# Turning the FFN input of an encoder block with fp32 products: the x part ahead, the projected row with a diagonal

### What is the reference?

```python
merged = gates[:, :, 0] * y_fox + gates[:, :, 1] * y_swa + gates[:, :, 2] * y_mem
x = x + rmsnorm(merged @ w_out[l], g_mix_post[l])      # rmsnorm(x, g) = x * rsqrt(mean(x*x) + EPS) * g
h = rmsnorm(x, g_ffn_pre[l])
a, c = jnp.split(h @ w_ffn_in[l], 2, axis=-1)
x = x + rmsnorm((jax.nn.silu(a) * c) @ w_ffn_out[l], g_ffn_post[l])
```

### What was edited?

Before, the sum x1 is made and multiplied by the gain, and the result is transposed. After, the turned input is the sum of two groups of fp32 products in the same PSUM bank: `x * g_ffn_pre` with the identity as the moving operand, issued ahead ("x_part"), and `projected row * g_mix_post * g_ffn_pre` with a diagonal matrix of the row's root factor. GpSimd makes `x * g_ffn_pre` and the product of the two gains at "attention_read". x1 itself, which the FFN's norm and the last residual need, is made on VectorE after the diagonal. Eight fp32 products of ones at "residual", whose result is not used, are left out.

```diff
-WARM_UP = (18, 8)
+WARM_UP = 18
...
+        for h in range(2):
+            self.add("x_part", h)
+        self.residual = ga, gb
         self.add("residual", ga, gb)
         for h in range(2):
             self.add("x1", h)
             self.turn(f"x1_{h}")
...
+    root_diag = ones
...
-    x1, x1g = term[:].rearrange("p a n -> p (a n)"), merged
+    x1, m_scaled = term[:].rearrange("p a n -> p (a n)"), merged
...
+    x_scaled_own = o[:].rearrange("p a n -> p (a n)")
...
         if name.startswith("x1_"):
-            return x1g_done, int(name[-1]) + 1
+            return rooted_diag, 1
... ScalarE
             elif kind == "m_square":
                 h, g, w = a
                 act.wait_ge(*used(w))
-                act.activation(x1g[:, HALF * h:HALF * (h + 1)], bank(g), ACT.Square,
+                act.activation(gate_bias[:, h, :], bank(g), ACT.Square,
                                accum_out=stat[:, h:h + 1]).then_inc(m_squared, 1)
... VectorE
+        def post_scaled(h, g):
+            cut = slice(HALF * h, HALF * (h + 1))
+            dve.tensor_tensor(x1[:, cut], bank(g), gains[:, 0, cut], ALU.mult).then_inc(acc_freed[g % ACC], 1)
...
                 dve.wait_ge(m_squared, h + 1)
-                dve.wait_ge(gains_loaded, 48)
+                dve.wait_ge(gains_merged, 1)
                 cut = slice(HALF * h, HALF * (h + 1))
-                dve.tensor_tensor(x1[:, cut], bank(g), gains[:, 0, cut], ALU.mult).then_inc(acc_freed[g % ACC], 1)
+                dve.tensor_tensor(m_scaled[:, cut], bank(g), gains[:, 1, cut], ALU.mult).then_inc(m_scaled_done, 1)
+                if h == 0:
+                    post_scaled(h, g)
             elif kind == "residual":
-                for g in a:
-                    dve.wait_ge(*freed(g))
+                ga, gb = a
                 dve.wait_ge(m_rooted, 1)
+                dve.tensor_scalar(root_diag[:], ident, stat[:, 4:5], None, ALU.mult).then_inc(rooted_diag, 1)
+                post_scaled(1, gb)
+                dve.wait_ge(*freed(ga))
                 dve.wait_ge(x_own_loaded, 16)
             elif kind == "x1":
                 h, = a
                 cut = slice(HALF * h, HALF * (h + 1))
+                if h == 1:
+                    dve.wait_ge(*freed(plan.residual[1]))
                 dve.scalar_tensor_tensor(out=x1[:, cut], in0=x1[:, cut], scalar=stat[:, 4:5], in1=x_own[:, cut],
                                          op0=ALU.mult, op1=ALU.add).then_inc(x1_done, 1)
-                dve.wait_ge(x1_done, h + 1)
-                dve.tensor_tensor(x1g[:, cut], x1[:, cut], gains[:, 1, cut], ALU.mult).then_inc(x1g_done, 1)
... GpSimd
+            elif kind == "attention_read":
+                pool.wait_ge(out_lo_done, 2)
+                pool.wait_ge(x_own_loaded, 16)
+                pool.wait_ge(gains_loaded, 48)
+                pool.tensor_tensor(x_scaled_own, x_own[:], gains[:, 1, :], ALU.mult).then_inc(x_scaled_ahead, 1)
+                pool.wait_ge(x_scaled_ahead, 1)
+                pool.tensor_tensor(gains[:, 1, :], gains[:, 0, :], gains[:, 1, :], ALU.mult).then_inc(gains_merged, 1)
... TensorE
-            if kind == "residual":
-                keep_clock(WARM_UP[1])
+            if kind == "x_part":
+                h, = a
+                n = plan.turn_of[f"x1_{h}"]
+                pe.wait_ge(turn_lo, n - 1)
+                pe.wait_ge(x_scaled_ahead, 1)
+                for i in range(4):
+                    at = P * (4 * h + i)
+                    pe.matmul(turn_ps[:, n % 2, P * i:P * (i + 1)], x_scaled_own[:, at:at + P], ident,
+                              start=(i == 0), stop=False, skip_group_check=True)
...
+                if name.startswith("x1_"):
+                    pe.wait_ge(m_scaled_done, int(name[-1]) + 1)
                 for i, source in enumerate(turn_source(name)):
-                    mm = pe.transpose(turn_ps[:, n % 2, P * i:P * (i + 1)], source, ident)
+                    out = turn_ps[:, n % 2, P * i:P * (i + 1)]
+                    if name.startswith("x1_"):
+                        mm = pe.matmul(out, source, root_diag[:], start=False, stop=True, skip_group_check=True)
+                    else:
+                        mm = pe.transpose(out, source, ident)
```

More of the change, by code:

```diff
@@ L569, in build_program @@
     m_squared, m_meaned, m_rooted = (sem(n) for n in ("m_squared", "m_meaned", "m_rooted"))
-    x1_done, x1g_done, x1_squared, x1_meaned, x1_rooted = (
-        sem(n) for n in ("x1_done", "x1g_done", "x1_squared", "x1_meaned", "x1_rooted"))
+    x1_done, x1_squared, x1_meaned, x1_rooted = (sem(n) for n in ("x1_done", "x1_squared", "x1_meaned", "x1_rooted"))
+    x_scaled_ahead, gains_merged, m_scaled_done, rooted_diag = (
+        sem(n) for n in ("x_scaled_ahead", "gains_merged", "m_scaled_done", "rooted_diag"))
     silued, y_half = sem("silued"), sem("y_half")
@@ L659, in turn_source @@
         if name.startswith("x1_"):
-            return [cut(x1g, 4 * int(name[-1]) + i) for i in range(4)]
+            return [cut(m_scaled, 4 * int(name[-1]) + i) for i in range(4)]
         if name.startswith("u"):
@@ L944, in _ @@
                 act.wait_ge(*used(w))
-                act.activation(x1g[:, HALF * h:HALF * (h + 1)], bank(g), ACT.Square,
+                act.activation(gate_bias[:, h, :], bank(g), ACT.Square,
                                accum_out=stat[:, h:h + 1]).then_inc(m_squared, 1)
             elif kind == "residual":
-                act.activation(silu[:, 0, 0:1], ones[:, 0:1], ACT.Silu)
+                act.activation(silu[:, 0, 0:1], minus_half[:], ACT.Silu)
             elif kind == "x1_square":
@@ L966, in _ @@
                 act.wait_ge(y_half, h + 1)
-                act.activation(x1g[:, HALF * h:HALF * (h + 1)], wide[:, h, :], ACT.Square,
+                act.activation(m_scaled[:, HALF * h:HALF * (h + 1)], wide[:, h, :], ACT.Square,
                                accum_out=stat[:, 10 + h:11 + h]).then_inc(y_squared, 1)
@@ L1444, in _ @@
         pe.wait_ge(ready, 1)
-        keep_clock(WARM_UP[0])
+        keep_clock(WARM_UP)
         for kind, *a in steps:
-            if kind == "residual":
-                keep_clock(WARM_UP[1])
+            if kind == "x_part":
[7 more added lines that the diff above has]
+                              start=(i == 0), stop=False, skip_group_check=True)
             elif kind == "v":
```

### What does the profiler show before the change?

The page is one execution under the profiler, slowest core; times in us unless marked ns, Lnnn a source line. Parts: engine busy times, 40 slices in busy tenths (PEclk is TensorE's granted clock), DMA queues, the critical chain, the costliest instruction groups (busy, mean ns, idle before and its releaser), DMA issues.

```text
span 389.6 us, 4847 instructions; the slowest of 8 cores (387.8 to 389.6 us)
## 1 busy us (share of the span) xinstructions
PE 363.7 (93%) x1734; PEld 292.9 (75%) x1734; DVE 301.3 (77%) x357; ACT 257.4 (66%) x364; POOL 54.9 (14%) x57
## 2 busy tenths in 40 slices
PE   6899999999998889999989999988779999999993
PEld 6688778888888679988867788766658888888872
DVE  3667524756777877877799999799869998899892
ACT  2587424746545767768866998576668767777771
POOL 2489200000050440000223000000210000000001
PEclk9899999999999989999999999999989999999998
DMA  8999510930341785356459999999999999999921
GB/s 229 334 322 334 181 56 0 294 85 0 108 163 54 216 274 186 136 177 223 140 144 336 176 270 294 290 338 341 331 309 323 339 332 336 299 337 342 324 100 54
DMA packets 25544, 88.91 MB, mean 228 GB/s; under 512 B 2984, under 2 KB 3240, under 8 KB 25512
## 3 DMA queue, kind: packets, MB, share of 16 engines
q1 hardware_dynamic: 23616, 84.42, 67.6%
q10 hardware_dynamic: 1904, 4.18, 4.1%
HBM read 88.06 MB, written 0.52 MB: 227 GB/s over the span
## 4 chain that ended last, share of the span: by engine, by line
PE 43%; DVE 29%; DMA 12%; ACT 8%; issue 6%; ACTq 0%; SPq 0%; DVEq 0%; POOLq 0%; POOL 0%
DVE w_lo L973 12%; DMA raw<-in_weights 8%; DMA raw_keys<-in_weights 5%; PE acc L1426 5%; PE acc L1432 5%; PE acc L387 5%; PE acc L389 5%; PE acc L388 5%; PE acc L1429 5%; PE turn_ps L1498 2%; DVE fk L1049 2%; ACT fk L829 2%; ACT w_hi L744 2%; PE wide L1408 2%; PE wide L1414 2%
## 5 line engine op out<-in xcount | busy, mean ns | idle before, releaser
L973 DVE TENSOR_TENSOR w_lo<-raw,w_hi 128x1024 fp32r<-128x1024 f32 x54 | 67.3, 1263 | 13.8 <-ACT w_hi L744 13.4
L973 DVE TENSOR_TENSOR w_lo<-raw_keys,w_hi 128x1024 fp32r<-128x1024 f32 x49 | 60.3, 1251 | 4.2 <-ACT w_hi L744 3.5
L744 ACT ACTIVATE w_hi<-raw 128x1024 fp32r<-128x1024 f32 x56 | 57.6, 1055 | 5.7 <-DMA raw<-in_weights 5.3
L744 ACT ACTIVATE w_hi<-raw_keys 128x1024 fp32r<-128x1024 f32 x50 | 51.6, 1055 | 3.0 <-DMA raw_keys<-in_weights 2.4
L387 PE MATMUL acc<-w_hi,xg 128*128 128x512 f32 (+1 forms) x80 | 30.8, 385 | 4.2 <-DVE w_lo L973 4.2
L389 PE MATMUL acc<-w_hi,xg 128*128 128x512 f32 (+1 forms) x80 | 30.5, 381 | 0.0
L388 PE MATMUL acc<-w_lo,xg 128*128 128x512 f32 (+1 forms) x80 | 30.4, 380 | 0.0
L973 DVE TENSOR_TENSOR w_lo<-raw_heads,w_hi 128x1024 fp32r<-128x1024 f32 x24 | 28.2, 1219 | 1.6 <-ACT w_hi L744 1.1
L1426 PE MATMUL acc<-w_hi,hT_hi 128*128 128x512 f32 x88 | 29.2, 413 | 0.0
L1432 PE MATMUL acc<-w_lo,hT_hi 128*128 128x512 f32 x88 | 28.1, 401 | 0.0
L1254 POOL TENSOR_SCALAR stat<-stat 128x1 f32<-128x1 f32 x3 | 2.9, 979 | 168.3 <-ACT merged L967 90.1
(11 more groups left out here) (229 smaller groups left out, 851.0 us busy)
## 6 DMA issues: line engine op xcount, KB each, us to landing
raw<-in_weights SPq DMA_DIRECT2D x56, 512.0 KB, 7.1
raw_keys<-in_weights SPq DMA_DIRECT2D x50, 512.0 KB, 18.6
raw_heads<-in_weights SPq DMA_DIRECT2D x24, 512.0 KB, 19.2
raw_tail<-in_weights SPq DMA_DIRECT2D x10, 512.0 KB, 19.1
raw<-in_x_rows SPq DMA_DIRECT2D x8, 512.0 KB, 12.9
x_in<-in_x_blocks SPq DMA_DIRECT2D x6, 512.0 KB, 12.4
gate_bias<-in_b_branch ACTq DMA_DIRECT2D x6, 256.0 KB, 11.1
x_in<-in_x_blocks SPq DMA_DIRECT2D x4, 256.0 KB, 9.0
```

Source lines behind the costliest of these rows:

```text
L744: act.activation(out, in_, ACT.Copy).then_inc(signal, 1)
L973: dve.tensor_tensor(out, whole, f32(high), ALU.subtract).then_inc(signal, 1)
```

### What were the times without the change?

| | us |
|---|---|
| time, median of 3 runs | 405.32 |
| lowest and highest run | 404.75, 406.29 |
| span of the profiled execution (core 4, the slowest) | 389.6 |
| spans of the 8 cores | 387.8 to 389.6 |
| TensorE busy | 363.7 (93%) |
| VectorE busy | 301.3 (77%) |
| ScalarE busy | 257.4 (66%) |
| GpSimd busy | 54.9 (14%) |
| moved by DMA | 88.91 MB, mean 228 GB/s |

### Did it help?

Faster: a run takes 1.1% less time than it did.

| | before | after |
|---|---|---|
| time, median of 20 runs each | 407.25 us | 401.53 us |
| lowest and highest run | 404.25, 424.54 | 399.66, 416.77 |
| ratio, 95% interval | | 0.9885 (0.9863 to 0.9908) |
| profiled execution, its time | | 404.51 us |
| spans of its 8 cores | 387.8 to 389.6 us | 394.7 to 402.6 us |

The kernel became faster by 1.15%, about 4.7 us. The ratio goes by the executions in the fast state alone, while the medians in the table, 5.7 us apart, take in all 20.

A forecast was written before the change was run, and what follows sets the result against it. It took a serial chain, with TensorE idle during VectorE's residual, to bound the changed stretch, and weight landings the end. Of TensorE's 4 to 5.5 us only 0.6 us would arrive: 405.3 - 0.6 = 404.7 us, range 403.2 to 405.9.

The forecast's parts named there:

- The step that failed: End of the FFN: last high split waits for its weights, leaving 0.7 us of slack, so about 0.6 us arrive.
- The rival that came true: Weight transfers: they have room that the DMA share hides, so 4 us arrive, 401.3 us; chance of faster 0.17.
- GpSimd's products: Ahead of the merge: two new 128x1024 products hold up VectorE; with late slow pairs together about +2 us.
- The chain itself: Root to first FFN product: only a 0.2 us diagonal precedes the eight products; FFN starts some 4.1 us earlier.
- The clock: TensorE around the FFN's start: shorter idle spares part of the low clock, another 1 us or so.
- TensorE's total of 4 to 5.5 us: TensorE alone: gain from the earlier FFN start plus the spared low clock, little of it expected to reach the end.
- the ways to slower: Late FFN waits lower the clock and GpSimd's products delay VectorE: together about +2 us, 407.5 us; chance of slower 0.10.
- six slow pairs of products: Late in the FFN: waits let the clock fall, so about six pairs cost 0.85 us and not 0.47 us.
- The waits of TensorE late in the FFN: Late in the FFN: the rest of TensorE's lead, beyond about 0.6 us, turns into waits.

The follow-up runs named there:

- the late turn: The kernel after, but TensorE starts each half of the turn only once x1 of that half is made; 397.73 us, ratio 1.007 to the kernel before.

### Why was the prediction wrong?

The prediction was 404.7 us with a range of 403.2 to 405.9, for a kernel before at 405.3: next to nothing. The measured ratio is 0.9885, about 4.7 us. Below, the way is the time from the end of the root (GpSimd's factor of the projected row) to TensorE's first FFN product; the FFN stage runs from that product to the last one; a split is ScalarE's and VectorE's making of the high and low part of a weight piece.

**The main cause of the outcome: TensorE goes from the root to the FFN without waiting for VectorE between the halves, and TensorE, not the weights, sets the FFN stage, so what is won there reaches the end.** At full clock the way went from 6.11 to 2.95 us. With nothing but waits for x1, half by half, put back into the changed kernel, the ratio to the kernel before was 1.007 (1.0022 to 1.0118), while the whole change on another chip of the same clock had 0.9929 (0.989 to 0.9968). On the very chip of the late turn, the change with half of each FFN weight piece had 0.992 (0.9877 to 0.9963).

The sum at full clock, in medians of the eight cores of one trace each (before, and the change on another occasion): the root ends 1.8 us later (279.4 to 281.3 us), the way is 3.2 us shorter, the stage 1.3 us shorter (97.2 to 95.9 us), and the last FFN product ends 2.6 us earlier (382.7 to 380.1 us). The time fell by 2.8 us at that clock. How late the root ends differs from trace to trace by about as much (281.7 us in a second trace of the kernel before), so the first of these terms is the least certain.

**The step that failed: that the landing of the weights leaves only 0.7 us of slack at the end, so that 0.6 us arrive.** Four things were wrong in it.
- The last high split, at 377.20 us, was taken to wait for its landing, since it came about one transfer after the one before. Its row names no wait for DMA, and the row ahead of it on ScalarE waits for TensorE. The kernel before, core 4:

```profile
376.82 0.47 ACT L962 ACTIVATE silu<-acc,stat 128x256 f32<-128x256 f32 x1 [0.16 <-PE acc L1432]
377.20 1.05 ACT L744 ACTIVATE w_hi<-raw 128x1024 fp32r<-128x1024 f32 x1
```

  In the changed kernel at full clock the last split began at 376.97 us on core 4, with the weights landed before 370 us, again 0.37 us after the start of that silu, and the product followed 2.75 us later, about as before (3.04 us). ScalarE reaches the split only behind the silu, and the silu waits for TensorE; when TensorE comes earlier, so does the split. The 0.7 us was a distance that moves along, not a slack.
- Only core 4 was looked at, the core with the longest span. Core 0 of the same trace had no split that waited for a landing from 340 us on, and its DMA share was 0.03 at 372 to 374 us.
- A DMA share of 1.00 was read as a bound. With half the bytes of each FFN piece the stage took 95.90 to 95.93 us, with all of them 95.91 to 95.94 us. A full queue that fills buffers ahead of the engine bounds nothing until the buffers run empty. That came only when the FFN started at 280.1 to 282.3 us (GpSimd's two products cut to 8 columns): then three of eight cores lost 2 us.
- The slack came from a trace at full clock and was taken off a time of 405.3 us that belongs to other, longer executions. In the trace of the changed kernel at the low clock the DMA share of core 4 was 0.04 or less from 372 us on, and its last split began at 383.29 us: the weights were over 10 us ahead.

**The rival that came true was in the prediction.** It said that if the transfers have room that the share hides, 4 us arrive, 401.3 us, and gave 0.17 to faster. In kind that is what happened. That the time was 401.53 us is partly luck: the kernel before stood at 407.25 us in the median of its 20 runs, and a cost of GpSimd's products and a gain of clock, neither in that number, stand against each other in it.

**The chain itself: right in kind, too large by 0.9 us.** The forecast had the FFN start 4.1 us earlier, with nothing but the diagonal between the root and the products, and the eight products done in 1.4 us. The lead is 3.16 us. The first product comes 1.05 us after the root and not 0.4 us, mostly because VectorE still scales the second projected half (0.67 us from the root to the diagonal); the diagonal takes 0.28 us rather than 0.2 us. The products take 2.02 us at full clock, as 16 records for what were 8 as transposes.

**The clock: right, "another 1 us or so".** The FFN stage took 96.7 to 98.1 us before and takes 95.9 us at full clock. Before, the pairs of products after the waits started 0.85 us apart, later ones 0.47 us. Putting the waits back brought the slow pairs back, in spite of fp32 products in place of transposes. Leaving out the eight products of ones in the old kernel gained nothing, 1.0032 (0.998 to 1.0085). TensorE's total of 4 to 5.5 us holds: 3.2 + 1.3 = 4.5 us.

**GpSimd's products: named among the ways to slower, but priced at next to nothing.** The prediction gave them and six slow pairs of products about 2 us together, and the pairs alone make 6 x 0.38 = 2.3 us of that (its 407.5 us is 405.3 + 2.2). Together the two 128x1024 products hold up the low splits that VectorE makes meanwhile by 3.75 us on an undisturbed core. VectorE sets the pace there: the stretch from the third of the six gates to the first merged product took 24.10 us against 20.33 us. By these numbers a core without other waits keeps only about 0.7 us of the 4.5 us. The measured cores kept more: at full clock the median of all spans fell by 1.65 us (387.7 to 386.05), that of the slowest core of each run by 2.45 us (390.5 to 388.05), and the slowest sets the time. A likely reason, argued from the traces and not tested: in the kernel before VectorE waited for gate biases in the same stretch (0.5 to 1.5 us on five of eight cores, up to 6.2 us on the slowest core of a second trace), and on such a core the hold-up falls partly into that wait. With the products cut to 8 columns the time fell by another 1.8 us; the intervals of the two ratios overlap.

The waits of TensorE late in the FFN, which the prediction also named, did not come in the changed kernel.

**What stays open.** The main result comes from executions with a granted clock of 0.81 in dense stretches and shows 4.7 us; at full clock the change gained 2.8 us (392.64 to 389.87), with intervals that meet (0.9863 to 0.9908, and 0.989 to 0.9968), so a difference between the two isn't shown. If there is one, more room for VectorE at the low clock is a doubtful reason: in the low-clock trace of the changed kernel that stretch before the merge still took 23.5 us on core 4, and VectorE was busy for all of 230 to 250 us. No trace of the kernel before at that clock was taken.

### What carries over to other kernels?

Before calling a saturated queue the bound, find an engine that waits for it in the stage, on several cores, and test whether the last step before the end waits for a landing or stands behind work that the busy engine releases: the second kind of distance moves along when the engine gets faster. Check that a time and the trace beside it come from executions of the same clock: here the distance from time to longest span, 15.7 us where 1.8 us is usual, gives it away. To shorten a serial hand-over, split a sum into the part that is known early and a part that needs only a small late factor; the small factor can be a diagonal in a product that must be made anyway. Here VectorE's scaling of the second half stood ahead of that factor; moving such work behind it was not tried. Work put on an idle engine is not free: price it by the busy engine's instructions that run meanwhile.

### What did the runs show of the hardware?

- A GpSimd product that reads two SBUF operands and a VectorE subtraction that reads two do not run side by side here, one waits for the other to end. These are durations of VectorE's low splits in the changed kernel at full clock, core 4 (lowest/median/highest ns, first and last start):

```profile
L979 DVE TENSOR_TENSOR w_lo<-raw_keys,w_hi x2: 1219/1992/2765, 233.4 to 240.3; 128x1024 fp32r<-128x1024 f32 x2
L979 DVE TENSOR_TENSOR w_lo<-raw_tail,w_hi x2: 1220/2322/3425, 235.1 to 236.2; 128x1024 fp32r<-128x1024 f32 x2
```

  GpSimd's second product ended at 238.67 + 3.27 = 241.94 us, and the split begun at 240.25 us ended at 243.02 us, 1.08 us later: about the time that one takes alone. The first ended at 238.59 us, and the split of 3.425 us, begun at about 236.2 us, ended at 239.67 us, again 1.08 us later. The page *SBUF — State Buffer* of the Trainium skill, section "SBUF: two separate sides", calls the pair of ports that the two engines share an exclusive lock held for a whole instruction; this trace agrees, with these numbers.
- The granted clock in dense stretches differed between occasions for nearly the same kernel: 1.00 on all cores looked at on three occasions, 0.81 to 0.87 on the one that measured the kernel after first. Neither a kernel nor its change explains it, as the stretch of 20 to 60 us, which the change does not touch, had 1.00 in the one and 0.90 in the other; whether the chip does, no run separates.
- The lower grant cost less than its number says. At 0.81 in 320 to 350 us core 0 of the kernel after made 119 products, where the same core and kernel made 133 at 1.00: 11% fewer. The FFN stage took 103.6 to 104.9 us against 95.9 us.
- After a wait of 1.9 us, a short burst and a wait of 2.9 us TensorE's first six products of the FFN ran at the low level of its clock, 1.2 GHz (0.85 us for a pair against 0.47 us at 2.4 GHz). With a single wait of 1.06 us between streams of fp32 products it stayed at 2.4 GHz (granted clock 1.00 over 275 to 290 us).
